# One more weight block rounded ahead of the gathered tokens, and the rest of the gathered block made on VectorE instead of GpSimd

## The diff under test

Both engines split block 36 before they wait for the gather (`4 * NF + 7` in place of `4 * NF + 6`). VectorE takes over `xl = xg - xh`: the call stands after its half of block 37. GpSimd has nothing left in the expert stage. For the first gather, ahead of expert 0, nothing moves.

```diff
@@ GpSimd @@
-            def gathered_lo(i):
-
-                pool.wait_ge(e_xgh, i + 1)
-                nc.gpsimd.tensor_tensor(xl, xg, xh.bitcast(F32), ALU.subtract).then_inc(e_xgl, 1)
...
-            passes(0)
...
@@ ScalarE @@
-                e_result("gather", 0, 4 * NF + 6)
+                e_result("gather", 0, 4 * NF + 7)
                 gathered_hi(i + 1)
@@ VectorE @@
+            def gathered_lo(i):
+
+                dve.wait_ge(e_xgh, i + 1)
+                V.tensor_tensor(xl, xg, xh.bitcast(F32), ALU.subtract).then_inc(e_xgl, 1)
...
-                o, free = e_result("gather", 0, 4 * NF + 6)
+                o, free = e_result("gather", 0, 4 * NF + 7)
                 gathered(i + 1)
                 dve.sem_inc(free, 1)
+                keep_up(4 * NF + 8)
+                gathered_lo(i + 1)
                 keep_up(UE)
```

More of the change, by code:

```diff
@@ L1956, in _ @@
             dve.sem_inc(e_drained[X], 1)
-            dve.wait_ge(e_xgh, 1)
-            V.tensor_tensor(xl, xg, xh.bitcast(F32), ALU.subtract).then_inc(e_xgl, 1)
+            gathered_lo(0)
             def expert(it, odd):
```

## What the kernel has to compute

```
logits = xt @ router_w                      # 256 tokens, 8 experts
top_vals, top_idx = top_k(logits, 2)
gates = softmax(top_vals)                   # share of each chosen expert
for e in range(8):                          # w1, w3: 1024 x 3584, w2: 3584 x 1024
    out = out + combine[:, e:e+1] * ((silu(xt @ w1[e]) * (xt @ w3[e])) @ w2[e])
```

## Baseline

| | |
|---|---|
| median of 3 runs | 2120.51 us (2117.59 to 2122.04) |
| the profiled execution's own time | 2122.64 us |
| its span, first to last instruction | 2120.9 us |
| TensorE (PE) busy | 1999.7 us, 94% |
| VectorE busy | 1562.0 us, 74% |
| ScalarE busy | 1298.4 us, 61% |
| GpSimd busy | 25.4 us, 1% |
| mean granted TensorE clock | 0.981 of full speed |

### One profiled run, no edit

One profiled execution on the slowest core, in us unless ns is written; L12 is line 12 of the kernel. 1 busy time (PEld: TensorE's weight loads), 2 busy tenths in 40 slices (PEclk: granted clock), 3 DMA queues, 4 the chain that ended last, 5 costly groups with the idle time before them and its releaser, 6 DMA issues.

```text
span 2120.9 us, 24636 instructions
## 1 busy us (share of the span) xinstructions
PE 1999.7 (94%) x9771; PEld 1616.1 (76%) x9771; DVE 1562.0 (74%) x1706; ACT 1298.4 (61%) x1541; POOL 25.4 (1%) x20
## 2 busy tenths in 40 slices
PE   5999999989989999899699999999999999999997
PEld 2666689977778888677587787878878787787875
DVE  6567578745655544566598998989989898998985
ACT  5366365545644443555376776867767676776864
POOL 1000000000000000000000000000000000000000
PEclk8999999999999999899799999999999999999999
DMA  9367445544245555243298998989989898998983
GB/s 336 126 230 266 160 158 193 185 159 139 103 171 183 180 190 186 99 154 125 80 331 335 356 375 304 377 318 361 371 309 373 323 358 326 354 370 307 373 325 116
DMA packets 249881, 534.68 MB, mean 252 GB/s; under 512 B 8306, under 2 KB 44146, under 8 KB 249632
## 3 DMA queue, kind: packets, MB, share of 16 engines
q1 hardware_dynamic: 248368, 528.91, 69.5%
q0 software_dynamic: 720, 2.88, 0.4%
q10 hardware_dynamic: 672, 1.25, 0.2%
HBM read 531.93 MB, written 1.06 MB: 251 GB/s over the span
## 4 chain that ended last, share of the span: by engine, by line
PE 82%; DVE 11%; ACT 4%; issue 2%; DMA 1%; ACTq 0%; SPq 0%; DVEq 0%
PE main L486 73%; DVE wlo L1555 5%; PE X L486 4%; PE Y L486 3%; ACT whi L1205 1%; PE Y L985 1%; DMA raw<-in_ada_w 1%; ACT xn L1236 1%; DVE al L1546 1%; PE X L985 0%; DVE work L1946 0%; DVE work L1829 0%; DVE work L1841 0%; DVE xn L1530 0%; DVE work L1843 0%
## 5 line engine op out<-in xcount | busy, mean ns | idle before, releaser
L1555 DVE TENSOR_TENSOR wlo<-raw,whi 128x1024 fp32r<-128x1024 f32 x994 | 1178.2, 1231 | 256.8 <-ACT whi L1205 249.0
L1205 ACT ACTIVATE whi<-raw 128x1024 fp32r<-128x1024 f32 x994 | 995.0, 1053 | 445.4 <-PE main L486 368.2
L486 PE MATMUL main<-whi,al 128*128 128x512 f32 x1504 | 599.8, 399 | 28.6 <-DVE al L1546 7.9
L486 PE MATMUL main<-whi,ah 128*128 128x512 f32 x1504 | 590.9, 393 | 0.0
L486 PE MATMUL main<-wlo,ah 128*128 128x512 f32 x1504 | 590.3, 392 | 0.0
L486 PEld LDWEIGHTS main<-whi,al 128*128 128x128 f32 x1504 | 285.8, 190 | 90.5 <-issue 33.5
L486 PEld LDWEIGHTS main<-whi,ah 128*128 128x128 f32 x1504 | 285.3, 190 | 61.2
L486 PEld LDWEIGHTS main<-wlo,ah 128*128 128x128 f32 x1504 | 286.2, 190 | 57.4
L486 PE MATMUL main<-whi,gl 128*128 128x512 f32 x560 | 223.6, 399 | 12.8 <-DVE wlo L1555 12.8
L486 PE MATMUL main<-whi,gh 128*128 128x512 f32 x560 | 221.3, 395 | 0.0
L486 PE MATMUL main<-wlo,gh 128*128 128x512 f32 x560 | 221.2, 395 | 0.0
(11 more groups left out here) (252 smaller groups left out, 1430.1 us busy)
## 6 DMA issues: line engine op xcount, KB each, us to landing
raw<-in_moe_w SPq DMA_DIRECT2D x338, 1024.0 KB, 6.0
raw<-in_dense_w SPq DMA_DIRECT2D x42, 1024.0 KB, 5.0
raw<-in_w_in SPq DMA_DIRECT2D x40, 1024.0 KB, 5.2
raw<-in_ada_w SPq DMA_DIRECT2D x24, 1024.0 KB, 7.1
raw<-in_w_up SPq DMA_DIRECT2D x22, 1024.0 KB, 5.2
raw<-in_w_down SPq DMA_DIRECT2D x11, 1024.0 KB, 4.9
raw<-in_w_o SPq DMA_DIRECT2D x8, 1024.0 KB, 5.3
raw<-in_ple_gate_w SPq DMA_DIRECT2D x8, 1024.0 KB, 5.4
```

What stands on the lines that cost most here:

```text
L486: ins = nc.tensor.matmul(out, lhsT, rhs, start=start, stop=stop)
L1205: fn(whi[:, s, half], raw[:, r, half], ACT.Copy).then_inc(sem, 1)
L1555: last = V.tensor_tensor(wlo[:, s, half], raw[:, r, half], whi[:, s, half].bitcast(F32), ALU.subtract)
```

## Measured

Change in run time: -0.58%.

The changed kernel takes **2108.11 us** (median of 4 runs, 2107.32 to 2108.69) against 2121.28 us (4 runs, 2117.59 to 2122.93). The ratio is 0.9942, 95% interval 0.9927 to 0.9957: 0.58% faster. A second set of runs gave 2108.32 against 2122.32 us, ratio 0.9935 (0.9922 to 0.9948). The forecast was 2105.5 us, range 2101 to 2112. The profiled execution spans 2106.8 us, after 2120.9 before.

The account below looks back on a forecast made before the run. TensorE was taken as the bound, with one 1.87 us stall per expert at block 36. Eight stalls, 15.0 us with nothing against it, off the median 2120.51 gave 2105.5 us, range 2101 to 2112.

Parts of the forecast that it names:

- The bound: Expert stage: TensorE bounds, busy 126.10 of 127.70 us per expert; only the 1.6 us standing still can be won.
- The stall's size: TensorE at block 36: 1.77 us late plus 0.10 for the restart, 1.87 us per expert.
- Blocks 36, 37, 38: Round the gather: block 36 done over 5 us early; block 37 has 1.65 us to spare, block 38 1.03.
- The spare of block 38: First block queued behind `xl`: VectorE done at 1293.83, TensorE wants it at 1294.86, spare 1.03 us.
- `xl` on VectorE: Behind VectorE's half of block 37: taken as 1.22 us like `wlo`, lower bound 1.14, upper 2.43.
- GpSimd's hold: First half of block 36 on VectorE: 1.39 us waiting for GpSimd's `xl`, inside the 1.87, not counted twice.
- The sum against the span: Whole profiled execution: 8 x 1.87 = 15.0 us won, nothing against it; span 2120.9 becomes 2105.9 us.
- The likeliest range: Whole kernel, likeliest case, chance 0.84: 2102 to 2109 us, 15.0 won less 0 to 3.6, and scatter.
- the tightest place: Block 38, spare 1.03 us; rival: stall partly returns at block 37 or 38, 2109.5 to 2113.5 us, chance 0.07.
- VectorE has no room: Rival, expert stage: VectorE pays all eight `xl` in full, 9.8 us, time 2115.3; chance 0.02.
- The no-change rival: At the gather: block 33's buffer is reported only by the first matmul after it; 2121.5 us, chance 0.04.
- The slower rival: Block 36 waits for block 34's buffer, until 1286.95: 23 us more, 2144; chance 0.03, including other slowdowns.

Follow-up runs that it names:

- the run that filled it: Changed kernel with `xl` made three times on VectorE at the same place, two results unused: 2120.07 us, ratio 0.9991 against the kernel before.
- order-only kernel: Kernel before with block 36 taken ahead of the gather on both engines, `xl` left on GpSimd: 2107.15 us, ratio 0.9931; again 2107.16 us, 0.9932.
- buffer late: Changed kernel with ScalarE waiting for block 34's report instead of block 33's before rounding block 36: 2152.38 us, ratio 1.0138 against the kernel before.

## Looking back

### Why the prediction was right, and where it missed

- *The bound.* Right: TensorE, with one stall per expert, and with it gone TensorE is busy 125.87 of 125.87 us.
- *The stall's size.* 1.87 us per expert forecast; 1.862 measured over seven experts.
- *Blocks 36, 37, 38.* Block 36 is rounded right behind the gather's first matmuls and its rest is done at 1281.79, 5.2 us ahead of TensorE at 1287.03; forecast were "over 5". The gain starts 0.08 us ahead of that end, as back-to-back instructions do, and `xh` starts at 1283.02, 5.16 us after the gather's start at 1277.86, where it was 1285.18 less 1280.09, 5.09 us. Cost 0.07, hidden (0 to 0.1 forecast). It comes from the report, 0.11 us later than worked out: the prediction took the first of the gather's 32 matmuls for its first whole product. The spare of block 38 was 1.0 us by the run that filled it (1.03).
- *`xl` on VectorE.* 1.22 us taken, 1.22 measured.
- *GpSimd's hold.* The 1.39 us lie inside the 1.87, as counted: the move alone gives 1.395 (8 times that is 11.2 us, for the 11.1 that the prediction worked out for the move by itself), the order alone 1.862, both 1.862. The rule of the Trainium skill on the shared port ("SBUF — State Buffer", "Who interferes with whom") is borne out by four durations, 1.84, 2.61, 3.36 and 3.45 us for the same 1.22 us of work.
- *The sum against the span.* 2105.9 forecast, 2106.85 measured. The missed term is what lies behind the last expert's block 36. I let it shift whole, and wrote that I saw no reason for a lower clock, though only of the expert stage; there the clock stayed at 1.00. Behind that point the changed kernel took 64.62 us for 63.45, and without block 36's restart 63.35: 1.28 us back of the 15.0, with 17.9 us at half rate for 7.4. About 0.5 of it follows the clock in the other profiles; the rest is open. By luck the part ahead of the stage was 0.38 us shorter in this profile, which hides as much of it.
- *The median.* 2105.5 forecast, 2108.11 measured. 0.8 of the 2.6 us is the kernel before, whose four runs have the median 2121.28 where the three known had 2120.51; the medians moved by 13.2 us, and by 14.0 in the second set, for the 15 forecast.
- *A small slip.* The likeliest range allows 8 x 0.45 us for `xl` at its upper bound and a spare 0.2 us shorter. Its own terms give 0.18 + 0.2 + 0.10 for the restart, 0.48. Nothing hangs on it.
- *The rivals.* Block 38 was the tightest place but did not stall. "VectorE has no room" is refuted by the order-only kernel and by the profile after: with and without `xl` on VectorE the experts are equally far apart. Its room behind `xl` is 1.0 us, though, not quite one instruction more, as the run with three shows. The Trainium skill, page "Perfetto Trace Analysis", section "Optimizing Scalar/DVE Operations", which the prediction cites for this rival, goes on to say that GpSimd and VectorE share an SBUF read port, so that moving work between the two might not help; the run with only the move agrees, 1.395 us per expert won by taking the work off GpSimd. The no-change rival fails on the gather's own report, which the profile names. The slower rival's mechanism is real. Forced, it made 2152.38 us, over the 2144 of the prediction, and cost 44 us over the changed kernel for the 38 expected, as the clock fell too.

### What to carry to other kernels

When an engine that works in order stands idle for a result, look at what is queued behind the waiting instruction and is already able to run: here one number, raised on ScalarE and VectorE, was worth 8 x 1.86 us (on ScalarE alone 8 x 1.08, as VectorE's second half then met GpSimd). An instruction on GpSimd is not free beside a VectorE that reads two SBUF tensors; see what VectorE starts during those 2.4 us, and keep it off the blocks without spare time. Two cures for one stall do not add up, so each must be run alone; and where run times scatter by several us, the distance between repeats inside one profile tells 0.03 us, as long as the repeats are alike.

### What the runs showed of the hardware that was not expected

- VectorE and GpSimd exclude each other by who starts first, to within 0.05 us: started 0.05 us after GpSimd, a 1.22 us subtraction took 3.45 us. GpSimd waits in the same way, 3.32 us for 2.42.
- A long stall costs more than its length. After TensorE stood 1.6 us the clock stayed at full rate (2.4 GHz) in all eight experts; after blocks 36 and 37 were late by 1.20 and 2.73 us it fell to half (1.2 GHz) in seven of eight, and after one stall of 3.9 us in eight of eight. In buffer late an expert with such a fall was 0.7 to 1.6 us longer than the one without.
- A restart after a wait for a weight block costs 0.10 us more at full clock: the first two matmuls stand 0.34 us apart for 0.234. The prediction read it from one stall of 1.77 us; it is the same behind stalls of 0.38 and of 3.9 us.
